# Expert weights w1 of pairs 3 to 13 in 4 MB pieces with 32 KB rows, into two neighbouring slots

## The edit

For pairs 3 to 13, w1 comes in four pieces of 4 MB instead of eight of 2 MB. A long piece holds four consecutive rows (32 KB) of one expert to a partition and goes into two neighbouring slots, whose one semaphore is that of the first slot. To match, the token channels are gathered at a stride of 4 in all pairs, and the 2 MB pieces of w1 in the other pairs take two neighbouring rows out of each group of four (16 KB as before). w2 is loaded as before. Slots are no longer given out in a fixed cycle: a rule takes, for each piece, the slot (or the two neighbouring slots) whose last user is the earliest. The scale of the final norm moves from slot 2 to slot 5.

```diff
--- before.py
+++ after.py
@@ -80,7 +80,33 @@
 assert TWO % SLOTS == 0
 
 SLOT_OF = [(5, 7, 2, 6, 0, 3, 1, 4)[n % SLOTS] for n in range(TWO)]
-FIRST_SLOT_OF = [(10, 6, 8, 5, 7, 2, 0, 3, 1, 4, 9)[n % DEPTH] for n in range(EP * PAIR_CHUNKS)]
+FREED = (10, 6, 8, 5, 7, 2, 0, 3, 1, 4, 9)
+LONG_FROM, LONG_TO = 3, 14
+
+
+def first_round_pieces():
+
+    pieces = []
+    for i in range(EP):
+        if LONG_FROM <= i < LONG_TO:
+            pieces += [(i, js) for js in ((0, 2), (1, 3), (4, 6), (5, 7), (8,), (9,), (10,), (11,))]
+        else:
+            pieces += [(i, (j,)) for j in range(PAIR_CHUNKS)]
+    held = {slot: (-1, n) for n, slot in enumerate(FREED)}
+    slot_of, signal_of, fills, held_by = {}, {}, {}, []
+    count = dict.fromkeys(FREED, 0)
+    for i, js in pieces:
+        choices = [(u,) for u in range(DEPTH)] if len(js) == 1 else [(u, u + 1) for u in range(DEPTH - 1) if u != R - 1]
+        slots = min(choices, key=lambda us: (max(held[u] for u in us), min(held[u] for u in us)))
+        held_by.append([held[u] for u in slots])
+        count[slots[0]] += 1
+        for u, j in zip(slots, js):
+            held[u] = (i, j)
+            slot_of[i, j], signal_of[i, j], fills[i, j] = u, slots[0], count[slots[0]]
+    return pieces, slot_of, signal_of, fills, held_by, count
+
+
+PIECES, FIRST_SLOT_OF, FIRST_SIGNAL_OF, FIRST_FILLS, HELD_BY, FIRST_COUNT = first_round_pieces()
 
 U_XNT, U_X, U_Q, U_K, U_V, U_Y, U_AP, U_RP, U_O, U_XNT2 = 0, 4, 8, 12, 16, 20, 32, 36, 40, 44
 
@@ -176,7 +202,7 @@
         unread = by_token(row(4))
         scaled_x = by_token(row(3))
         y_whole = row(3)[:, NB:2 * NB]
-        fnb = ring[:, 2, 0:D]
+        fnb = ring[:, 5, 0:D]
 
         ident = sb("ident", [P, P])
         before = sb("before", [P, P], bf16)
@@ -290,8 +316,8 @@
 
         def rows_of(k):
 
-            first = k // 2 * 2 * P + k % 2
-            return slice(first, first + 2 * P - 1, 2)
+            first = k // 4 * 4 * P + k % 4
+            return slice(first, first + 4 * P - 3, 4)
 
         def use(n):
 
@@ -328,7 +354,7 @@
 
         def slot_number(r, i, odd, j):
 
-            return FIRST_SLOT_OF[i * PAIR_CHUNKS + j] if isinstance(r, int) else SLOT_OF[odd * PAIR_CHUNKS + j]
+            return FIRST_SLOT_OF[i, j] if isinstance(r, int) else SLOT_OF[odd * PAIR_CHUNKS + j]
 
         def slot(n):
 
@@ -409,10 +435,11 @@
 
                 dst = slot(s)
                 if j < W1_CHUNKS:
-                    first = 2 * P * (j // 2)
+                    first = 4 * P * (j // 4)
                     sp_.dma_start(dst.rearrange("p (e n) -> p e n", e=1),
-                                  moe_w1[0, bass.ds(i * 2 + j % 2, 1), first:first + 2 * P, :]
-                                  .rearrange("e (p k) n -> p e (k n)", k=2)).then_inc(slot_full[s], 16)
+                                  moe_w1[0, bass.ds(i * 2 + j % 2, 1), first:first + 4 * P, :]
+                                  .rearrange("e (p h k) n -> p e h (k n)", h=2, k=2)[:, :, j // 2 % 2, :]) \
+                       .then_inc(slot_full[s], 16)
                     return
                 first = 4 * P * ((j - W1_CHUNKS) // 2)
                 sp_.dma_start(dst.rearrange("p (e n) -> p e n", e=1),
@@ -423,13 +450,14 @@
 
                 dst = slot(s).rearrange("p (e n) -> p e n", e=2)
                 if j < W1_CHUNKS:
-                    first = 2 * P * (j // 2)
-                    src = moe_w1[0, bass.ds(i * 2, 2), first:first + 2 * P, :].rearrange("e (p k) n -> p e k n", k=2)
+                    first = 4 * P * (j // 4)
+                    src = moe_w1[0, bass.ds(i * 2, 2), first:first + 4 * P, :].rearrange("e (p k) n -> p e k n", k=4)
                 else:
                     first = 4 * P * ((j - W1_CHUNKS) // 2)
                     src = moe_w2[0, bass.ds(i * 2, 2), first:first + 4 * P, :] \
                         .rearrange("e (p a k) n -> p e a (k n)", a=2, k=2)
-                sp_.dma_start(dst, src[:, :, j % 2, :]).then_inc(slot_full[s], 16)
+                row_ = j % 4 if j < W1_CHUNKS else j % 2
+                sp_.dma_start(dst, src[:, :, row_, :]).then_inc(slot_full[s], 16)
 
             def wait_used(g, j):
 
@@ -452,15 +480,28 @@
                 else:
                     wait_used(g - 1, j + PAIR_CHUNKS - SLOTS)
 
+            def load_long(s, j, i):
+
+                dst = ring[:, s:s + 2, :].rearrange("p a b -> p (a b)") if s < R else \
+                    arena[:, 2 * s - 8:2 * s - 4, :].rearrange("p a b -> p (a b)")
+                first = 4 * P * (j // 4)
+                sp_.dma_start(dst.rearrange("p (e n) -> p e n", e=1),
+                              moe_w1[0, bass.ds(i * 2 + j % 2, 1), first:first + 4 * P, :]
+                              .rearrange("e (p k) n -> p e (k n)", k=4)).then_inc(slot_full[s], 16)
+
             def first_load(n):
 
-                i, j = divmod(n, PAIR_CHUNKS)
-                if n >= DEPTH:
-                    wait_used(*divmod(n - DEPTH, PAIR_CHUNKS))
-                if (i == 0 and j < FINE_TO) or (i == EP - 1 and j >= FINE_FROM):
-                    load_fine(FIRST_SLOT_OF[n], j, i)
+                i, js = PIECES[n]
+                j, s = js[0], FIRST_SLOT_OF[i, js[0]]
+                for g, old in HELD_BY[n]:
+                    if g >= 0:
+                        wait_used(g, old)
+                if len(js) == 2:
+                    load_long(s, j, i)
+                elif (i == 0 and j < FINE_TO) or (i == EP - 1 and j >= FINE_FROM):
+                    load_fine(s, j, i)
                 else:
-                    load(FIRST_SLOT_OF[n], j, i)
+                    load(s, j, i)
 
             def load_final_scale(r):
 
@@ -516,9 +557,10 @@
             def next_expert_load(until):
 
                 for n in range(loaded[0], until):
-                    if n % PAIR_CHUNKS == SLOTS and n // PAIR_CHUNKS < EP - 1:
-                        sp_.wait_ge(bias_ready, n // PAIR_CHUNKS + 1)
-                        load_biases(sp_, bass.ds(n // PAIR_CHUNKS * 2 + 2, 2))
+                    i, js = PIECES[n]
+                    if js[0] == SLOTS and i < EP - 1:
+                        sp_.wait_ge(bias_ready, i + 1)
+                        load_biases(sp_, bass.ds(i * 2 + 2, 2))
                     first_load(n)
                 loaded[0] = until
 
@@ -559,7 +601,7 @@
             wait_mix_chunk_used(sp_, CH_O)
             next_expert_load(8)
             wait_mix_chunk_used(sp_, CH_O + 1)
-            next_expert_load(EP * PAIR_CHUNKS)
+            next_expert_load(len(PIECES))
             load_final_scale(0)
             further_rounds(sp_, load_round)
 
@@ -986,7 +1028,7 @@
                                  for e in range(2)]
                         if fine or k % 2 == 0:
                             for j in (k,) if fine else (k, k + 1):
-                                pe.wait_ge(slot_full[slot_number(r, i, odd, j)], slot_fill(r, i, odd, j))
+                                pe.wait_ge(slot_full[slot_signal(r, i, odd, j)], slot_fill(r, i, odd, j))
                         for b in (0, 2, 1, 3):
                             for e in range(2):
                                 s = slice(e * CAP, (e + 1) * CAP)
@@ -1079,13 +1121,17 @@
                 last_scatter(r)
 
 
+            def slot_signal(r, i, odd, j):
+
+                return FIRST_SIGNAL_OF[i, j] if isinstance(r, int) else slot_number(r, i, odd, j)
+
             def slot_fill(r, i, odd, j):
 
-                s = slot_number(r, i, odd, j)
+                s = slot_signal(r, i, odd, j)
                 before_ = 16 * len([n for n in range(MIX_CHUNKS) if n % RAW == s])
                 if isinstance(r, int):
-                    return before_ + 16 * FIRST_SLOT_OF[:i * PAIR_CHUNKS + j + 1].count(s)
-                before_ += 16 * FIRST_SLOT_OF.count(s)
+                    return before_ + 16 * FIRST_FILLS[i, j]
+                before_ += 16 * FIRST_COUNT[s]
                 in_two = 16 * SLOT_OF.count(s)
                 upto = 16 * SLOT_OF[:odd * PAIR_CHUNKS + j + 1].count(s)
                 assert in_two * EP // 2 == 384
```

## What the kernel has to compute

```python
def clamped_swiglu(h):
    glu, lin = jnp.split(h, 2, axis=-1)
    glu = jnp.minimum(glu, SWIGLU_LIMIT)
    lin = jnp.clip(lin, -SWIGLU_LIMIT, SWIGLU_LIMIT)
    return glu * jax.nn.sigmoid(SWIGLU_ALPHA * glu) * (lin + 1.0)

def moe_ffn(xn, router_w, router_b, w1, b1, w2, b2):
    ...
    def step(acc, blk):
        e, tok, g = blk
        h = x_pad[tok] @ w1[e] + b1[e]
        y = clamped_swiglu(h) @ w2[e] + b2[e]
        return acc.at[tok].add(y * g[:, None].astype(y.dtype)), None
    ...
```

## Baseline

| | before |
|---|---|
| median of three runs | 1210.41 us (1209.57 to 1212.88) |
| the profiled execution | 1209.76 us |
| its span | 1208.0 us |
| PE busy | 1130.1 us (94%) |
| DVE, ACT, POOL busy | 392.3, 272.0, 77.7 us |
| read from HBM | 447.87 MB |
| queue of SyncE (q1) | 54048 packets, 447.69 MB |

### Profiler output for the unedited kernel

How to read it: one execution, slowest core, us unless ns; L and a number is a source line. 1 busy time by engine, 2 the same in 40 slices (tenths; PEclk the granted TensorE clock), 3 DMA queues, 4 the chain that set the end, 5 groups by cost and what they waited for, 6 DMA issues and landing times.

```text
span 1208.0 us, 14573 instructions
## 1 busy us (share of the span) xinstructions
PE 1130.1 (94%) x6038; PEld 602.7 (50%) x6038; DVE 392.3 (32%) x679; ACT 272.0 (23%) x459; POOL 77.7 (6%) x71
## 2 busy tenths in 40 slices
PE   8999999999999999998988989989898989798997
PEld 6998999996434344343434343434343434243432
DVE  5997765655221222111111111111111212121212
ACT  6566666333101021010101010101010202020102
POOL 2000014200000000000000000000000000000000
PEclk9999999999999999999999999999999999999999
DMA  8646355779999999999999999999999999999995
GB/s 265 210 140 251 112 196 212 288 266 387 427 419 426 426 426 427 428 426 429 426 429 426 426 427 428 425 426 428 426 428 427 428 427 426 427 428 426 428 421 204
DMA packets 55903, 449.86 MB, mean 372 GB/s; under 512 B 8192, under 2 KB 10336, under 8 KB 29984
## 3 DMA queue, kind: packets, MB, share of 16 engines
q1 hardware_dynamic: 54048, 447.69, 89.8%
q10 hardware_dynamic: 1792, 1.25, 0.4%
HBM read 447.87 MB, written 1.05 MB: 372 GB/s over the span
## 4 chain that ended last, share of the span: by engine, by line
issue 78%; PE 16%; POOL 3%; ACT 1%; DVE 1%; DMA 0%; ACTq 0%; POOLq 0%; DVEq 0%
PE bank L668 4%; PE bank L670 4%; PE bank L669 4%; POOL arena L651 2%; PE bank L1052 1%; PE bank L739 1%; PE bank L781 0%; PE bank L791 0%; DMA arena<-in_norm_scale 0%; PE bank L803 0%; POOL xnL L610 0%; PE bank L776 0%; ACTq L1115 0%; ACT high_w L1145 0%; POOL recL L633 0%
## 5 line engine op out<-in xcount | busy, mean ns | idle before, releaser
L993 PE MATMUL bank<-ring,arena 128*64 128x512 f32 x1184 | 354.5, 608 | 33.3 <-DMA ring<-in_moe_w 22.6
L993 PE MATMUL bank<-arena 128*64 128x512 f32 x864 | 282.1, 609 | 25.3 <-DMA arena<-in_moe_w 13.9
L993 PEld LDWEIGHTS bank<-ring,arena 128*64 128x64 f32 x1184 | 112.0, 140 | 194.9 <-issue 194.9
L993 PEld LDWEIGHTS bank<-arena 128*64 128x64 f32 x864 | 88.8, 140 | 147.8 <-issue 147.4
L1052 PE MATMUL bank<-arena 128*64 128x512 f32 x560 | 161.8, 597 | 0.0
L1052 PE MATMUL bank<-ring,arena 128*64 128x512 f32 x464 | 140.4, 597 | 0.0
L1361 ACT ACTIVATE arena<-arena 128x512 f32<-128x512 f32 x32 | 20.2, 630 | 523.7 <-DVE arena L1810 523.7
L1832 DVE SCALAR_TENSOR_TENSOR yL<-bank,slot_gate,yH 128x512 fp32r<-128x512 f32 x31 | 23.3, 750 | 288.6 <-ACT yH L1376 288.6
L668 PE MATMUL bank<-xnH,high_w 128*128 128x256 f32 x384 | 111.5, 290 | 0.6 <-DVE low_w L1462 0.4
L669 PE MATMUL bank<-xnL,high_w 128*128 128x256 f32 x384 | 108.6, 283 | 0.0
L670 PE MATMUL bank<-xnH,low_w 128*128 128x256 f32 x384 | 108.6, 283 | 0.0
(11 more groups left out here) (252 smaller groups left out, 1096.6 us busy)
## 6 DMA issues: line engine op xcount, KB each, us to landing
ring<-in_moe_w SPq DMA_DIRECT2D x103, 2048.0 KB, 40.6
arena<-in_moe_w SPq DMA_DIRECT2D x89, 2048.0 KB, 40.6
ring<-in_w_in SPq DMA_DIRECT2D x13, 2048.0 KB, 7.9
ring<-in_w_attn_proj SPq DMA_DIRECT2D x2, 2048.0 KB, 8.6
ring<-in_w_rec_proj SPq DMA_DIRECT2D x2, 2048.0 KB, 7.9
ring<-in_w_out SPq DMA_DIRECT2D x2, 2048.0 KB, 10.8
arena<-in_x SPq DMA_DIRECT2D x2, 512.0 KB, 4.5
ring<-in_w_in SPq DMA_DIRECT2D x2, 512.0 KB, 7.1
```

Source lines behind the costliest of these rows:

```text
L993: last = mm(H[b][s, :], xgT[:, k, s], w[e][:, b * NB:(b + 1) * NB], start=False, stop=(k == W1_CHUNKS - 1))
```

## Timing with the edit

Change in run time: +0.82%.

The changed kernel takes 1220.24 us (median of four runs, 1219.28 to 1221.06) against 1210.08 us for the kernel before in the same comparison: a ratio of 1.0082, 95% interval 1.0069 to 1.0095. It is 10.2 us slower. The profiled execution took 1221.06 us, with a span of 1219.3 us.

What follows compares the result with a forecast made beforehand. The prediction took the weight stream to bound the kernel: 1210.4 us less 3.6 us from longer rows, with nothing added for PE or the queue, gives 1206.8 us, range 1203.0 to 1212.0 us.

Steps and rivals of the forecast that it cites:

- The bound: From about 250 to 1188 us weight loading at 427 GB/s bounds the kernel; a pair streams in 58.9 us, PE needs 52.0.
- The gain of longer rows: Long pieces, 432 us of stream: 32 KB rows at 430.6 GB/s against 427 save 3.6 us, perhaps 1.5 to 6.
- The step that failed: Gather in all pairs: token rows at a stride of 4 cost PE time not on the path; no size given.
- 8 us of work at its thinnest: Queue, with 4 MB pieces waiting for two neighbouring slots: it still holds about 8 us of work, so it never runs dry.
- the next pair's 8 MB: PE begins a pair at 19.6 us, ends at 71.6, before the next pair's first 8 MB at 78.5: no PE time added.
- The rival: Thinner lead: queue dry about 1 us in each of 11 pairs, gain intact, 1217.8 us; no own chance, slower 0.19.

## Afterwards

### Why the prediction was wrong

**The main cause.** The gather of the token rows at a stride of 4 float32 elements made each of its TensorE weight loads 329 ns long instead of 196 ns. A pair of experts took PE 55.7 us instead of 52.0 us where PE never starves. Undoing the stride alone, with all long pieces kept, brought the kernel from 1220.24 to 1207.67 us (the new order of the rows of w1 stayed; the token channels then do not meet their weight rows, so the values are others, but the work is the same); keeping the stride and undoing the long pieces left it at 1215.86 us (the kernel before: 1210.08 us beside the changed kernel and 1209.73 us beside these two).

**The bound.** The forecast said that the stream of weights bounds the kernel, at 427 GB/s from about 250 to 1188 us. That held for the kernel before, and from 600 to 1150 us it still holds after the change (429 GB/s). It did not hold at either end of the changed kernel. At the start the transfers wait for PE to free one of the 11 slots, and too few of them are in the queue to bridge a longer wait (358 GB/s from 295 to 345 us); at the end the stream is over and PE alone runs.

**The gain of longer rows** was sized well. Forecast: about 10 ns of fixed cost per packet, 430.6 GB/s for 32 KB rows, 3.6 us. In the window from 600 to 1150 us, where two thirds of the bytes come in long rows, the rate is 429 GB/s after 427; a mix of one third at 427 and two thirds at 430.6 gives 429.4. With long pieces everywhere as in the change and a stride of 2, the kernel was 2.1 us faster than the kernel before; with the stride of 4 kept only in the pairs that have long pieces, 3.7 us faster (1206.47 against 1210.13 us).

**The step that failed** is the sentence that the gather's PE time at a stride of 4 is not on the path. It was left without a price, and all that followed used 52.0 us for a pair. Its price was 3.7 us for each of 16 pairs, and it came on the path in three places:

- In pairs 0 to 2 PE frees slots later: the wait of the queue for the first slot that PE frees after a gather grew from 12.5 to 16.2 us. The rate from 295 to 345 us fell to 358 GB/s, with long pieces and without; with stride 2 in these pairs it was 403. A loss of 45 x 50 = 2.3 MB is 5.3 us.
- At the first long pieces, in pair 3, the queue ran dry for about 3 us (375 GB/s from 420 to 445 us). The forecast gave the queue 8 us of work at its thinnest, with PE in time. PE was 10.4 us late, and 10.4 - 8 = 2.4 us is of a size with the pause that was seen. The pause vanished without the long pieces, and it vanished with stride 2 in pairs 0 to 2 alone, the long pieces untouched. Stride 2 in those three pairs was worth 9 us in all (1211.10 against 1220.24 us).
- At the end PE is behind. An estimate from the stream's rate shows how: with 4 MB pieces PE begins pair 13 19.6 us into its stream and ends it 55.7 us later, at 75.3 us; the next pair's first 2 MB pieces are there at 58.9 + 9.8 = 68.7 us. PE starts pair 14 6.6 us behind, and catches up only 58.9 - 55.7 = 3.2 us in it. With 52.0 us it would start 2.9 us behind and make up 6.9. The forecast checked this order against the next pair's 8 MB only, which fits between long pairs, and not against the short pieces of pairs 14 and 15. The estimate leaves PE 3.4 us behind at the start of the last pair. The traces show 22.6 us from the end of the stream (where its rate has fallen to a half) to the end of the span, where it had been 17.8: 4.8 us more, and no wait of PE for weights after 1075 us. With the stride of 4 but only 2 MB pieces it was 17.4 us, so this loss needs both parts of the change. With stride 2 in pairs 0 to 2 it was 21.4 us; stride 2 in pairs 14 and 15 as well took it back to 18.0 us and the time from 0.08% over to 0.27% under the kernel before.

**The rival**, a queue that runs dry by about 1 us in each pair with long pieces (1217.8 us), came near the time by luck, for another reason. The queue paused for some 3 us at the first long pieces, and only with a late PE. With stride 2 throughout it held 429 GB/s from 445 to 1150 us, and it did not pause at the first long pieces; 1 us lost in each pair of about 59 us would have left, by my estimate, some 422 GB/s.

**What a page adds.** The Trainium skill, Advanced Engine Details and Errata, section Memory Cachelines, says that SBUF has lines of 16 bytes and that an operand needs at least two hits on a line to be read at full rate. At a stride of 2 float32 elements there are two hits on a line, at 4 there is one. The weight loads of the gather agree: 192, 196 and 329 ns at strides of 1, 2 and 4. One reading does not fit so simply: the transposes of the activations also read their stationary operand at a stride of 4, before the change and after, and their weight loads had medians of 209 and 211 ns. Four of them in a row took 0.56 us, 140 ns each, where 32 of the gather at a stride of 4 took 7.54 us, 236 ns each. What sets them apart was not tried, so why a stride of 4 slows the loads of the gather stays open; that it does is shown by the runs that change the stride alone.

### What to carry to other kernels

When a transfer is made longer by giving a partition more rows, the operand that meets those rows has to be reordered to match; price that reordering before calling it off the path (here a stride of 4 in float32 made the weight loads of the gather 329 ns long instead of 196). PE was busy 94% of the time and waited 58.6 us for weights, but none of that slack lay at the start, where the stream waits for PE to free slots, or after the end of the stream. So ask of each stage, and not of the average, what 3.7 us per turn would do. A layout that pays in the middle can be kept there and left out of the first and last turns: that made this change 0.27% faster instead of 0.82% slower.

### What was not expected of the hardware

- The weight load of a 128x128 float32 operand for the gather took 192 ns at a stride of 1, 196 ns at 2 and 329 ns at 4: not in proportion, but mostly a step between 2 and 4. Weight loads of transposes at a stride of 4, with medians of 209 and 211 ns, did not show it.
- Rows of 32 KB instead of 16 KB still raised the rate of a stream that was already busy throughout, from 427 to 429 GB/s with two thirds of the bytes in long rows. The same bytes went in 47712 packets instead of 54048.
- The costs of two parts of a change did not add up: 6.1 us for the stride alone, -2.1 us for the long pieces alone, 10.2 us for both.
